# K projection moved ahead of the last transposes, V's second half in two stretches, head weights through ScalarE's queue

## The edit

- The first K half (`project(1, 0)`) of differential head i+1 is issued at the end of head i, after `weigh(NT-3)` and ahead of `turn(NT-1)`; the last head stands outside the loop, without it.
- V goes to banks 6 and 7 in place of 4 and 5. Its second half is issued as tiles 0 and 1, then tiles 2 and 3, with `scores(1)` (differential) or `turn(0)` and `scores(2)` (neighbourhood) between them. The wait for the copies of V moves from the first `turn` to the first `weigh`.
- ScalarE issues the loads of the next head's weights at tile 1 of a head; SyncE issues all bias transfers in one loop.
- WARM is 20, was 70.

```diff
-WARM = 70
+WARM = 20
@@ SyncE
-            load_head((0, 512, 1024), 0, diff["w_in"])
+            load_head((0, 512, 1024), 0, na["w_in"])
-            with sp_.Fori(0, QS) as q:
+            with sp_.Fori(0, GRID_W) as q:
                 spread_bias(q)
-            with sp_.Fori(1, DIFF_HEADS) as i:
-                sp_.wait_ge(diff["proj"], i * 6)
-                load_head((0, 512, 1024), i, diff["w_in"])
-                with sp_.Fori(0, QS) as q:
-                    spread_bias(i * QS + q)
-            sp_.wait_ge(diff["proj"], 6 * DIFF_HEADS)
-            load_head((1536, 2048, 2560), 0, na["w_in"])
@@ TensorE, differential
+            project(1, 0, diff)
+            def diff_head(i, final_head):
+                project(1, 1, diff)
+                project(0, 0, diff)
+                project(0, 1, diff)
+                pe.wait_ge(diff["out_copied"], i * 8 + BANKS)
+                pe.wait_ge(diff["squared"], i * 8 + BANKS)
+                project_values(0, range(4), diff)
                 scores(0)
-                project_values(1, diff)
-                for t in range(NT):
+                project_values(1, (0, 1), diff)
+                scores(1)
+                project_values(1, (2, 3), diff)
+                for t in range(1, NT):
                     if t + 1 < NT:
                         scores(t + 1)
-                    if t >= 1:
-                        turn(t - 1)
+                    turn(t - 1)
                     if t >= 2:
                         weigh(t - 2)
+                if not final_head:
+                    pe.wait_ge(diff["biased"], i * 16 + 16)
+                    pe.wait_ge(diff["w_in"], i * 48 + 48)
+                    project(1, 0, diff)
                 turn(NT - 1)
                 weigh(NT - 2)
                 weigh(NT - 1)
@@ TensorE, neighbourhood
                 scores(0)
                 scores(1)
-                project_values(1, na)
+                project_values(1, (0, 1), na)
                 for u in range(16):
                     turn(u)
                     if u + 2 < 16:
                         scores(u + 2)
+                    if u == 0:
+                        project_values(1, (2, 3), na)
                     if u >= 1:
                         weigh(u - 1)
@@ ScalarE
+            def load_next(i):
+                for j in range(3):
+                    at = (i + 1) * P + (i + 1) // DIFF_HEADS * (1536 - HALF) + j * HALF
+                    act.dma_start(wqkv[:, j, :, :], w_in[0, :, bass.ds(at, P)]
+                                  .rearrange("(k p) n -> p k n", p=P)).then_inc(diff["w_in"], 16)
-                    if t == 0:
+                    if t == 1:
                         values_copy(i, 1, diff)
+                        load_next(i)
```

More of the change, by code:

```diff
@@ L364, in spread_bias @@
                                       .rearrange("h a (r c) -> h (a r) c", r=n), src).then_inc(setup["bias_made"], 16)
-            QS = GRID_W // DIFF_HEADS
             sp_.wait_ge(setup["rpb_in"], 16)
-            load_head((0, 512, 1024), 0, diff["w_in"])
+            load_head((0, 512, 1024), 0, na["w_in"])
             sp_.wait_ge(setup["mkv_made"], 3)
@@ L691, in _, with project, project_values @@
             pe.wait_ge(setup["mkv_copied"], 5)
[L693 to L705, removed]
+            def project(j, n, ns):
+                for k in range(KD):
+                    last = pe.matmul(bank(2 * j + n), wqkv[:, j, k, :], hT[:, k, n * HALF:(n + 1) * HALF],
+                                     start=(k == 0), stop=(k == KD - 1))
+                last.then_inc(ns["proj"], 1)
+            def project_values(n, tiles, ns):
+                for t in tiles:
                     for k in range(KD):
-                        last = pe.matmul(bank(4 + n)[:, t * P:(t + 1) * P], hT[:, k, (4 * n + t) * P:(4 * n + t + 1) * P],
+                        last = pe.matmul(bank(6 + n)[:, t * P:(t + 1) * P], hT[:, k, (4 * n + t) * P:(4 * n + t + 1) * P],
                                          wqkv[:, 2, k, :], start=(k == 0), stop=(k == KD - 1))
-                last.then_inc(ns["proj"], 1)
+                if tiles[-1] == 3:
+                    last.then_inc(ns["proj"], 1)
             def score(out, c2, t, first, w):
@@ L716, in score @@
                                  start=False, stop=True)
-            with pe.Fori(0, DIFF_HEADS) as i:
-                project_keys(i, diff)
-                project_values(0, diff)
+            pe.wait_ge(na["w_in"], 48)
+            project(1, 0, diff)
[6 more added lines that the diff above has]
+                project_values(0, range(4), diff)
                 pe.wait_ge(diff["split"], i * SPLITS + SPLITS)
@@ L732, in turn @@
                 def turn(t):
-                    if t == 0:
-                        pe.wait_ge(diff["proj_copied"], i * COPIES + COPIES)
                     pe.wait_ge(diff["comb"], i * 8 + t + 1)
@@ L742, in weigh @@
                 def weigh(t):
+                    if t == 0:
+                        pe.wait_ge(diff["proj_copied"], i * COPIES + COPIES)
                     pe.wait_ge(diff["turned_copied"], i * 8 + t + 1)
@@ L762, in _ @@
                 weigh(NT - 1)
+            with pe.Fori(0, DIFF_HEADS - 1) as i:
+                diff_head(i, False)
+            diff_head(DIFF_HEADS - 1, True)
+            pe.wait_ge(diff["w_in"], DIFF_HEADS * 48)
             pe.wait_ge(diff["out_copied"], DIFF_HEADS * 8 + BANKS)
@@ L766, in _ @@
             with pe.Fori(0, NA_PAIRS) as i:
-                project_keys(i, na)
-                project_values(0, na)
+                pe.wait_ge(na["w_in"], i * 48 + 48)
+                for j in (1, 0):
+                    for n in range(2):
+                        project(j, n, na)
+                pe.wait_ge(na["out_copied"], i * 16 + BANKS)
+                project_values(0, range(4), na)
                 pe.wait_ge(na["split"], i * SPLITS + SPLITS)
@@ L783, in turn @@
                     chunks = -(-na_window(u // 2)[1] // P)
-                    if u == 0:
-                        pe.wait_ge(na["proj_copied"], i * COPIES + COPIES)
                     pe.wait_ge(na["exp"], i * 16 + u + 1)
@@ L796, in weigh @@
                     chunks = -(-width // P)
+                    if u == 0:
+                        pe.wait_ge(na["proj_copied"], i * COPIES + COPIES)
                     pe.wait_ge(na["turned_copied"], i * 16 + u + 1)
@@ L1131, in values_copy @@
                 act.wait_ge(ns["proj"], i * 6 + 5 + n)
-                act.activation(v_sb[:, 4 * n:4 * n + 4, :].rearrange("p t n -> p (t n)"), bank(4 + n), ACT.Copy).then_inc(
+                act.activation(v_sb[:, 4 * n:4 * n + 4, :].rearrange("p t n -> p (t n)"), bank(6 + n), ACT.Copy).then_inc(
                     ns["proj_copied"], 1)
+            def load_next(i):
[3 more added lines that the diff above has]
+                                  .rearrange("(k p) n -> p k n", p=P)).then_inc(diff["w_in"], 16)
             for s in (diff["out_copied"], diff["squared"]):
```

## What the kernel has to compute

```
h = rmsnorm(x);  qkv = h @ w_in
# differential attention, 4 heads: two score maps per head (64 wide), values 128 wide
p = softmax(q @ k.T / 8 - slope * |i - j|);  a = p[0] - lam * p[1];  o = rmsnorm(a @ v)
# neighbourhood attention, 8 heads on a 64-column grid, window 8 x 16, learned bias
o = softmax(q @ k_window.T / 8 + rpb) @ v_window
x = x + concat(o_diff, o_na) @ w_out
x = x + cross_attention(rmsnorm(x), rmsnorm(mem))
x = x + moe(rmsnorm(x))              # top 4 of 32 experts
y = rmsnorm(x)
```

## Where the time went without the edit

| | |
|---|---|
| time before, median of 3 | 2660.53 us (2660.21 to 2660.56) |
| profiled execution | 2669.43 us, span 2667.7 us |
| TensorE matmul busy | 2537.2 us, 95% |
| VectorE busy | 983.4 us, 37% |
| ScalarE busy | 587.0 us, 22% |
| chain that ended last | PE 81%, SPq 10%, issue 5%, DMA 2% |

### Its profile

The page is one execution under the profiler, slowest core; times in us unless marked ns, Lnnn a source line. Parts: engine busy times, 40 slices in busy tenths (PEclk is TensorE's granted clock), DMA queues, the critical chain, the costliest instruction groups (busy, mean ns, idle before and its releaser), DMA issues.

```text
span 2667.7 us, 44323 instructions
## 1 busy us (share of the span) xinstructions
PE 2537.2 (95%) x15923; PEld 1999.8 (75%) x15924; DVE 983.4 (37%) x2415; ACT 587.0 (22%) x1099; POOL 357.9 (13%) x526
## 2 busy tenths in 40 slices
PE   7999999999998969999999999999999999999994
PEld 4766677777644767878878787887888788788782
DVE  3553564443321522342322334333233432333433
ACT  4543554433211500110111111111111111111111
POOL 3000000000000140111211111211121121112122
PEclk9999999999999969999999999999999999999997
DMA  5101121010101254896967799989677996888984
GB/s 189 43 18 41 41 59 47 24 46 23 57 0 64 95 178 146 296 341 225 309 230 267 263 314 340 311 283 317 230 268 255 317 327 235 280 265 290 316 290 147
DMA packets 254534, 519.49 MB, mean 195 GB/s; under 512 B 40864, under 2 KB 67200, under 8 KB 254480
## 3 DMA queue, kind: packets, MB, share of 16 engines
q1 hardware_dynamic: 236336, 476.41, 50.3%
q0 software_dynamic: 18144, 42.35, 6.9%
HBM read 489.15 MB, written 44.78 MB: 200 GB/s over the span
## 4 chain that ended last, share of the span: by engine, by line
PE 81%; SPq 10%; issue 5%; DMA 2%; ACT 1%; DVE 1%; POOL 0%; DVEq 0%; POOLq 0%; ACTq 0%
PE PS L991 39%; PE PS L1001 17%; SPq L363 9%; PE PS L840 4%; PE PS L699 4%; PE PS L1012 3%; PE PS L975 2%; PE PS L707 2%; PE PS L800 2%; PE PS L790 1%; PE PS L855 1%; PE PS L900 1%; PE PS L658 1%; PE PS L925 1%; PE PS L866 1%
## 5 line engine op out<-in xcount | busy, mean ns | idle before, releaser
L991 PE MATMUL PS<-hT,arena 128*128 128x128 f32 (+2 forms) x8192 | 1049.2, 291 | 14.0 <-issue 13.9
L991 PEld LDWEIGHTS PS<-hT,arena 128*128 128x128 f32 x8192 | 1045.3, 191 | 14.5 <-issue 14.5
L1001 PE MATMUL PS<-arena,work 128*128 128x512 f32 x1024 | 451.5, 594 | 0.0
L1601 DVE TENSOR_SCALAR hT<-PS,b1T 128x192 f32<-128x192 f32 x256 | 107.0, 418 | 743.7 <-PE PS L991 743.7
L1243 ACT ACTIVATE hT<-hT 128x192 f32<-128x192 f32 x256 | 92.9, 363 | 1279.3 <-DVE hT L1603 1279.3
L1001 PEld LDWEIGHTS PS<-arena,work 128*128 128x128 f32 x1024 | 189.5, 190 | 220.4 <-issue 220.4
L699 PE MATMUL PS<-hT,arena 128*128 128x512 f32 x512 | 221.6, 593 | 6.0 <-DMA arena<-in_w_in 4.2
L699 PEld LDWEIGHTS PS<-hT,arena 128*128 128x128 f32 x512 | 96.6, 190 | 125.4 <-issue 120.6
L584 POOL DMA_INDIRECT total<-hT x32 | 52.1, 1627 | 949.2 <-DVE hT L1615 893.6
L1615 DVE SCALAR_TENSOR_TENSOR hT<-PS,hT 128x512 f32<-128x512 f32 x64 | 48.0, 751 | 254.3 <-PE PS L1001 254.3
L1625 DVE TENSOR_TENSOR hT<-PS,work 32x256 f32<-32x256 f32 x256 | 107.2, 419 | 65.6 <-PE PS L1012 51.3
(11 more groups left out here) (185 smaller groups left out, 2376.1 us busy)
## 6 DMA issues: line engine op xcount, KB each, us to landing
arena<-in_w SPq DMA_DIRECT2D x128, 2048.0 KB, 12.6
arena<-in_w SPq DMA_DIRECT2D x32, 4096.0 KB, 17.6
work<-in_b SPq DMA_DIRECT2D x32, 512.0 KB, 18.3
arena<-in_w_in SPq DMA_DIRECT2D x24, 512.0 KB, 5.3
work<-na_bias SPq DMA_DIRECT2D x4, 1472.0 KB, 6.1
total<-xres SPq DMA_DIRECT2D x9, 512.0 KB, 3.6
xres<-in_x SPq DMA_DIRECT2D x8, 512.0 KB, 12.0
h_rows<-work SPq DMA_DIRECT2D x8, 512.0 KB, 2.7
```

The lines of the kernel that those rows point to most:

```text
L991: last = pe.matmul(bank(m % 2)[:, g * CAP:g * CAP + cols], buf[:, k, g, (m % 4) * P:(m % 4 + 1) * P], xT[:, k, 0:cols], start=(k == 0), st ...
L1001: last = pe.matmul(bank(2 + h), actT[:, k, 0:P], wD[:, k, h * HALF:(h + 1) * HALF], start=(k == 0), stop=(k == KF - 1))
L1601: dve.tensor_scalar(ep[:, m % 2, 1, :], bank(m % 2)[:, CAP:2 * CAP], b1T[:, bass.ds(e * 16 + 8 + m, 1)], 1.0 + LIMIT, ALU.add, ALU.min)
```

## Measured

The edit hardly moved the run time (-0.45%).

| | before | after |
|---|---|---|
| median (5 runs each) | 2660.53 us (2659.79 to 2661.30) | 2649.77 us (2647.11 to 2653.86) |
| ratio after to before, 95% interval | | 0.9955 (0.9941 to 0.9968) |
| profiled execution, span | 2669.43, 2667.7 us | 2653.86, 2652.1 us |

The account below looks back on a forecast made before the run. In differential heads TensorE keeps step with VectorE's chain, so an earlier chain start or a TensorE wait that goes moves the time. Terms 11.6 + 4.2 + 4 - 1 = 19 us give 2641.5 us, 8 in 10 between 2627 and 2651.

Parts of the forecast that it names:

- the wrong term: Neighbourhood heads: the 3.1 us of waits for V's copy go, with a little of the waits behind them, 4 us gained.
- the split: Differential heads: V's second half in two pieces starts VectorE's tile 2 bias sooner, 2.9 us a head, 11.6 in all.
- Weights: Head starts: ScalarE asks for the weights at tile 1, so TensorE's 4.2 us of waits for weights go.
- SyncE's queue isn't on the path: Bias and weight loads: SyncE's queue loses its gates but isn't on the path; no gain counted.
- Early K projection: Differential heads: takes no work away and stands after the combination wait, 1.7 us a head, so that row's 6.7 us stay.
- 50 transposes fewer: Before the gathered rows arrive: idle transposes worth nothing; slower first transposes may cost 1 us.
- its way to a slower kernel: TensorE's program: if code is being fetched, two more such gaps, 28 us, for 2669 us; chance of slower 0.05.
- The gap of 13.9 us ahead of the experts: Ahead of the first expert matmul: 13.94 us with no releaser but issue, possibly TensorE's code being fetched; losing it gives 2628 us.

## Looking back

### Why the prediction came out as it did

The time, 2649.8 us, fell inside the range of 2627 to 2651, near its slow end, and on the forecast side; the gain of 10.8 us was a little more than half of the 19 forecast. One term of the sum had the wrong sign, and two things were left out: the pace of SyncE's queue, and what the number of instructions ahead of the experts' loop does to that loop. With the wrong term the time lay 1.2 us from the edge of the range, so that it held is in part luck.

**Main cause.** The kernel gained because V's second half no longer stands in one block between the first and second scores of a differential head, so VectorE's chain of bias, maximum and combination comes to the third query tile 2.7 us sooner in each of four heads, and because the weights of the next head no longer come from SyncE's queue, which held the heads to its own pace. With V put back whole there, and the weights still on ScalarE's queue, the kernel took 2659.0 us, a ratio to before of 1.000 where the change has 0.9955, and the stage grew from 326.1 to 336.9 us. The prediction had 11.6 us for the split; the stage shows 10.7. The step was right. Its own terms, about 1.9, 3.7, 1.9, 3.7 and half of 1.9 us, add up to 12.15 and not to 12.0 us, which is 2.7 us a head, as measured.

**Weights: right in size, wrong on the queue.** It counted 4.2 us for waits that ScalarE's earlier loads would end. They ended; the differential stage is 14.3 us shorter, of which 3.6 aren't the split's. But it also said that SyncE's queue isn't on the path, and there it failed. Before, this queue was never held up by TensorE: it issued bias transfers and weight loads without a pause from 45 us on, with 85.2 to 86.2 us from one head's weights to the next, and the weights of the third and fourth differential heads and of the first neighbourhood pair arrived just after TensorE was ready for them (waits of 1.72, 1.32 and 1.18 us). It issued the weights of the first neighbourhood pair at 378.77, and they let TensorE go on at 386.46; with the change this pair begins at 371.19. At its old order and pace the queue would still have delivered them at about 386, so by this estimate the split alone would have gained next to nothing in this stage. So the other queue is what lets the gain of the split through, far more than the 4.2 us counted for it. This is read from the two traces; no run tried the split with the old queue.

**Early K projection.** It said that this fills no wait. With the projection back at the start of its head the kernel took 2649.3 us, half a microsecond from the change as it is, and the differential stage 326.1 us as with it. Right.

**Neighbourhood heads: the wrong step.** "The 3.1 us of waits for V's copy go, with a little of the waits behind them: 4 us." The stage became 5.6 us longer. The change put V's second stretch behind the first transposes in TensorE's program but left the copy of V ahead of the copy of those transposes in ScalarE's. ScalarE, which runs its program in order, then holds back a copy whose data is ready, and TensorE idles 2.0 us in each of the four pairs; behind the idle time the granted clock is in the main at 1.2 GHz in place of 2.4 for 3 to 4 us in three of the four, which costs another 1.5 us each. With those two copies swapped, and nothing else, the kernel took 2638.9 us, 10.8 less (9.0 by the ratios), and the stage 299.2 us in place of 311.1. The prediction read TensorE's order from the diff and not ScalarE's, though the differential part of the same diff moves the copy by one tile and the neighbourhood part doesn't. The miss of 9.6 us in this term is more than the whole shortfall of 8.2 us, 19 forecast against 10.8.

**50 transposes fewer: half right.** It gave them no worth and 1 us of cost through slower matmuls. Matmuls at the lower clock are there, though among the first expert's rather than among the first transposes, which took 3.67 us before and 3.66 after. Before, from the first expert matmul on (stretches, granted clock in the third column from the end):

```profile
1006.78:1008.00 1.22, 1.22 (x4) 1.22 (x5) 0.00 (x0) 0.00 (x0) 0.00 (x0) 0.50 0.07 13
...
1010.00:1011.00 1.00, 1.00 (x8) 1.00 (x7) 0.00 (x0) 0.00 (x0) 0.00 (x0) 1.00 0.00 0
```

After:

```profile
998.67:1000.00 1.33, 1.33 (x4) 1.33 (x5) 0.00 (x0) 0.00 (x0) 0.00 (x0) 0.50 0.04 12
...
1002.00:1003.00 1.00, 1.00 (x5) 1.00 (x5) 0.00 (x0) 0.00 (x0) 0.00 (x0) 0.50 0.00 0
...
1005.00:1006.00 1.00, 1.00 (x8) 1.00 (x7) 0.00 (x0) 0.00 (x0) 0.00 (x0) 1.00 0.00 0
```

The clock is back about 3 us behind the first expert matmul before and 5.5 us after; the first expert costs 1.3 us more. With V whole ahead of the first transposes of the neighbourhood heads, a kernel that also has 20 idle transposes, it was back after 3 us, so the later return came in five of the six traces with 20, not in all. What the step missed is larger: with 70 transposes put back the kernel took 2653.7 us, 3.9 more by the medians and 6.1 by the ratios (0.9978 less 0.9955, times 2660.5), and with 100 empty instructions in their place 2654.1 us. In both, 42 transfers of instructions run in the experts' loop, where the change has 3, and the loop takes 3.8 us more. The prediction had named fetched code as its way to a slower kernel. Fetches do go with lost time here, but in the experts' loop, and leaving the 50 transposes out avoided them. The gap of 13.9 us ahead of the experts, which it took for their sign, stayed (14.6 us). That this gap is a fetch too isn't shown.

The page "Runtime: NRT & Kernel Launch" of the Trainium skill (section "Instruction fetch mechanics") says that each engine's instruction memory is a FIFO refilled in blocks of 16 KiB, and that crossing a block's end is mostly hidden. The traces agree on the block: 30 transfers, 0.49 MB, 16 KB each. On the rest the trace of before differs if its two gaps are fetches: TensorE idle for 1.35 and 4.59 us, in the second case with the DMA engines fully busy (share 1.05 from 1352 to 1356). Why one place of the loop needs 3 blocks and another 42 stays open, as does why before, also with 70 transposes, had only 9.

**Sum.** The two stages of heads give -14.3 and +5.6 us, together -8.7 of the 10.8 measured. The other 2.1 us aren't explained. The 3.9 us of the fewer transposes can't simply be added: they are measured against the changed kernel with 70, whose loop had 42 transfers, and before had 9. Stages also differ without a reason in their code: from mixing to the first expert the eight kernels of this study took 313.1 to 316.4 us. The trace of before shows 9.5 us more for the experts' loop, but that execution was 8.9 us above its kernel's median, so this isn't the typical cost.

### What to carry to other kernels

When work moves in one engine's program, write down the order of every in-order engine that evacuates its results: a copy that waits for the moved work must stand behind the copies that are ready sooner. Before you count what a wait is worth, look whether the queue that ends it was ever held up: one that never pauses can set the pace, and then quicker work elsewhere gains little until that queue is relieved (the estimate above, which no run tried). A loop's time can depend on how many instructions stand ahead of it; when a stage that the diff doesn't touch changes, count the transfers of instructions in it before looking for a cause in the data. And compare stages, not spans, where the profiled execution is far from the median.

### What was not expected of the hardware

- An idle time of 2.0 us of TensorE was followed by a granted clock of 0.55 and 0.60 in one neighbourhood pair, and by 1.00 in the same pair of another run with the same wait: 77.7 against 76.25 us. Over five traces the clock fell behind 13 of 20 such waits. Part of the spread of the changed kernel's times may come from there: those without the wait spread by 0.55 us (V whole in the neighbourhood heads) and 0.97 us (copies swapped), the change itself by 6.75 us.
- 100 instructions without work, put where TensorE waited anyway, cost 4.3 us by the medians and 4.0 by the ratios; 39 more transfers of code came in the loop behind them, and that loop took 3.8 us more.
